# Where in a decoder step the eight window copies from DRAM to DRAM are issued

### What does this kernel compute?

```python
k_alls = [jnp.concatenate([win_k[g], k_d[:, :, g]], axis=1) for g in range(N_GROUPS)]
...
y = x + rmsnorm(swiglu(rmsnorm(x, g_pre_ffn), w_gate_up, w_down), g_post_ffn)
...
win_rows.append(k_alls[g][:, -buf_lens[g]:])   # buf_lens = 128, 512, 2048
win_rows.append(v_alls[g][:, -buf_lens[g]:])
```

### Which lines change?

The eight copies are issued at slabs 118, 130, 142, ... 202 (`S_LATE` is 98) in place of slabs 12, 16, 20, ... 40. What is copied, and by which queue, stays.

```diff
 COPIES = [(x, q) for q in range(4) for x in "kv"]
-COPY_AT = {12 + 4 * n: n for n in range(len(COPIES))}
+COPY_AT = {S_LATE + 20 + 12 * n: n for n in range(len(COPIES))}
```

### What did one profiled run look like?

The page is one execution under the profiler, slowest core; times in us unless marked ns, Lnnn a source line. Parts: engine busy times, 40 slices in busy tenths (PEclk is TensorE's granted clock), DMA queues, the critical chain, the costliest instruction groups (busy, mean ns, idle before and its releaser), DMA issues.

```text
span 952.1 us, 14108 instructions; the slowest of 8 cores (944.1 to 952.1 us)
## 1 busy us (share of the span) xinstructions
PE 722.8 (76%) x6266; PEld 442.4 (46%) x6266; DVE 193.7 (20%) x323; ACT 150.2 (16%) x263; POOL 67.7 (7%) x90
## 2 busy tenths in 40 slices
PE   1799998989888999997577675766666666666565
PEld 0335676778646887773333342333333333333232
DVE  3741333233325133230010200000000000000001
ACT  2320212122313213211210210000000000000010
POOL 2020122001001111000310000000000000000000
PEclk9999999999988999999999899999999999999999
DMA  9999899999999999999999999999999999999994
GB/s 261 331 325 311 257 298 296 315 285 324 321 323 328 330 340 309 325 322 329 310 363 335 341 339 335 343 339 337 337 338 342 335 339 332 342 336 342 337 343 175
DMA packets 49011, 306.27 MB, mean 322 GB/s; under 512 B 6671, under 2 KB 7167, under 8 KB 16191
## 3 DMA queue, kind: packets, MB, share of 16 engines
q1 hardware_dynamic: 38644, 269.28, 84.9%
q0 software_dynamic: 7264, 24.61, 8.4%
q10 hardware_dynamic: 3042, 11.47, 3.5%
HBM read 297.39 MB, written 12.13 MB: 325 GB/s over the span
## 4 chain that ended last, share of the span: by engine, by line
DMA 62%; PE 32%; DVE 2%; ACT 1%; SPq 1%; issue 1%; DVEq 0%; ACTq 0%
DMA raw<-in_w 58%; PE ps L875 8%; PE ps L851 5%; PE ps L853 5%; PE ps L852 4%; PE ps L871 3%; DMA out_kv_own<-v_own 2%; DMA d_bias<-bias_rows 2%; PE ps L1069 1%; PE ps L968 1%; DVE lo L1517 1%; PE ps L972 1%; PE ps L991 1%; SPq L637 1%; ACT hi L1204 0%
## 5 line engine op out<-in xcount | busy, mean ns | idle before, releaser
L875 PE MATMUL ps<-raw,m_st 128*40 128x256 f32 x1664 | 204.0, 390 | 106.7 <-DMA raw<-in_w 102.1
L875 PEld LDWEIGHTS ps<-raw,m_st 128*40 128x40 f32 x1664 | 101.6, 118 | 205.3 <-DMA raw<-in_w 109.3
L875 PE MATMUL ps<-raw,h_own 128*40 128x256 f32 x960 | 123.0, 401 | 12.5 <-DMA raw<-in_w 7.9
L851 PE MATMUL ps<-h_ctx_hi,hi 128*128 128x264 f32 x384 | 114.7, 299 | 11.6 <-DVE lo L1517 8.0
L875 PE MATMUL ps<-raw,hid_st 128*40 128x256 f32 x704 | 84.8, 382 | 44.5 <-DMA raw<-in_w 44.3
L853 PE MATMUL ps<-h_ctx_hi,lo 128*128 128x264 f32 x384 | 111.9, 291 | 0.0
L852 PE MATMUL ps<-h_ctx_lo,hi 128*128 128x264 f32 x384 | 111.8, 291 | 0.0
L875 PEld LDWEIGHTS ps<-raw,h_own 128*40 128x40 f32 x960 | 56.3, 121 | 65.3 <-issue 16.4
L875 PEld LDWEIGHTS ps<-raw,hid_st 128*40 128x40 f32 x704 | 42.5, 116 | 88.1 <-DMA raw<-in_w 45.0
L851 PEld LDWEIGHTS ps<-h_ctx_hi,hi 128*128 128x128 f32 x384 | 75.3, 196 | 16.0 <-DVE lo L1517 9.5
L852 PEld LDWEIGHTS ps<-h_ctx_lo,hi 128*128 128x128 f32 x384 | 75.7, 197 | 0.0
(11 more groups left out here) (290 smaller groups left out, 508.4 us busy)
## 6 DMA issues: line engine op xcount, KB each, us to landing
raw<-in_w SPq DMA_DIRECT2D x251, 1024.0 KB, 32.4
kv<-in_win_k POOLq DMA_DIRECT2D x6, 512.0 KB, 12.4
kv<-in_win_v POOLq DMA_DIRECT2D x6, 512.0 KB, 10.6
out_win_k<-kv ACTq DMA_DIRECT2D x6, 448.0 KB
out_win_v<-kv ACTq DMA_DIRECT2D x6, 448.0 KB, 10.2
x_ctx<-in_x_ctx SPq DMA_DIRECT2D x2, 1056.0 KB, 15.1
out_win_k<-in_win_k ACTq DMA_DIRECT2D x4, 512.0 KB, 9.9
out_win_v<-in_win_v ACTq DMA_DIRECT2D x4, 512.0 KB, 9.9
```

The source lines that it names most:

```text
L851: mm(out, w_hi[:, i, c], h_ctx_hi[:, k, :], start=k == 0, stop=False)
L875: ins = mm(ps[LO * half:LO * half + N, b_, 0:HW], st[:, k, :], w[:, 2 * u + i, HW * half:HW * half + HW], start=k == k0, stop=k == k1 - 1)
```

### How long did it take before?

| | us |
|---|---|
| median of 3 runs (lowest to highest) | 952.07 (948.48 to 960.65) |
| the profiled execution's own time | 953.88 |
| span of its slowest core (of all cores) | 952.1 (944.1 to 952.1) |
| TensorE busy in the span | 722.8 (76%) |
| ScalarE busy in the span | 150.2 (16%) |

### What was predicted before the run?

The prediction took DMA to bound the late part and TensorE, more nearly, the early one. It summed 952 + 12.4 - 5 = 959 us and leaned to 958, with 950 to 968 in 8 of 10 cases.

### What happened to the run time?

Run time went up by 1.2%.

| | before, us | after, us |
|---|---|---|
| median of 4 runs (lowest to highest) | 952.67 (948.48 to 960.65) | 962.23 (960.47 to 964.82) |
| the profiled execution's own time | 953.88 | 960.47 |
| its slowest core (of all cores) | 952.1 (944.1 to 952.1) | 958.7 (953.5 to 958.7) |

The medians differ by 9.6 us. The ratio of the two, taken without executions in which one die ran at a lower granted clock, is 1.0116, with a 95% interval of [1.0081, 1.0151]: about 11 us slower, within the 2% band but clear of the noise.

A forecast was written before the change was run, and what follows sets the result against it.

The forecast's parts named there:

- DMA sets the late pace and TensorE the early one: From 570 to 670 us DMA is always busy at 339 GB/s; from 64 to 184 us TensorE is the nearer bound.
- the copies cost 12.4 us late: Late, the moved 4.19 MB at 339 GB/s add 12.4 us, all on the path to the end.
- its slower side: Late, a copy may cost more than its bytes, as it reads and writes shared memory; at twice the price, 970 us.
- about 5 us come back early: From the early stretch the copies leave, only TensorE's waits for loads come back, about 5 us.
- the 7.1 us that TensorE is not busy: Upper limit on the early gain: TensorE's 7.1 us not busy in the 120 us from 64 to 184 us.
- the wait for split weights: From 64 to 330 us, TensorE waits 7.5 us in three waits for DVE lo, whose chain begins with a load.
- The other side: Freed early DMA time turns wholly into lead: 14 us back against 12.4 paid late, giving 950 us.
- a ring short of weights: Early, the six-buffer ring lacks weights more often than the named waits show, so 14 us come back.

### Why the time came out 11 us slower, and where the prediction missed

The main cause: moved late, the copies go where the DMA stream sets the pace, and there a copy from device memory to device memory costs about twice its bytes; early, where TensorE is nearer to the bound, the same copies cost about half as much. Leaving the eight copies (4.19 MB) out gave 939.0 us (0.9877 of the kernel before); with them early it was 950.7, with them late 962.2. So the late place costs 23 us and the early one 12, each unsure by some 6 us, and the difference is the 11 us of the outcome. (The early and late parts are also timed by two landmarks: the first matmul on slab 104 of the weights, behind the early part, and the first on slab 208, behind all late copies.)

- That DMA sets the late pace and TensorE the early one: this held. TensorE was 90% to 98% busy in the stretches that the copies left, and late the added DMA time showed in full at the end. The fall of TensorE's granted clock late (1.00 to 0.90 in 670 to 770 us) is no cause: with no copies at all it was 0.89 from 540 to 800 us on a core that took 321.5 us from slab 104 to slab 208.
- That the copies cost 12.4 us late, 4.19 MB at 339 GB/s: this term of the sum failed, by a factor of about two. Only the read of each copy done late gave 949.4 us (10 over no copies; 12 by the ratios), only a write of the same size 951.8 us (13 over; 12 by the ratios), both together in the copy 23 over. Between the first matmul of slab 104 and that of slab 208 lay 321.5 us with no copies, 334.9 with reads, 337.0 with writes and 347.1 with copies: 13.4 and 15.5 against 25.6. In 500 to 900 us one core's queues moved 135.94 MB with no copies and 136.05 with the reads. With the copies they moved 131.87, and with the copies' 4.19 MB counted a second time 136.06. Counting what is read and written, 8.39 MB at 339 GB/s, gives 24.7 us. Cutting the copies into 4 KB pieces left the time at 963.3 us, so it is not the length of their runs (16 KB). The prediction had this as its slower side, twice the price and 970 us; the time stayed below that because more came back early than was forecast.
- That about 5 us come back early, and no more than the 7.1 us that TensorE is not busy from 64 to 184 us: this step failed as well; some 12 us came back. Core 5, the slowest before, gained more than most. On it the same 3504 matmuls up to the end of the gates took 431.7 us before and 413.4 after, 18.3 us less. TensorE's idle time fell from 49.0 to 38.2 us; 7.4 of these 10.8 are the wait for split weights (8.0 us before, 0.6 after), which the forecast read as 7.5 and credited with 5. Its busy time fell from 382.67 to 375.20 us, as the matmuls ran at a granted clock of 0.98 in place of 0.96. Neither this nor the idle time beyond the 120 us (from 184 to 330 us TensorE was busy 132.88 us before and 137.73 after) was in the bound, though two of the eight copies were issued at 184.3 and 208.3 us, beyond it. Core 5 of the kernel before:

```profile
64.00:184.00 120.00, 112.87 (x966) 79.29 (x963) 36.28 (x71) 25.86 (x37) 18.89 (x25) 0.96 0.96 295
184.00:330.00 146.00, 132.88 (x1255) 101.16 (x1255) 48.51 (x70) 35.59 (x56) 13.97 (x16) 0.94 0.99 318
...
0.00:431.70 431.70, 382.67 (x3504) 273.00 (x3508) 146.90 (x236) 102.93 (x166) 56.37 (x81) 0.96 0.97 311
```

Core 5 of the kernel after, without the copies; the last stretch ends at the same matmul as above:

```profile
64.00:184.00 120.00, 118.09 (x1048) 84.08 (x1046) 38.60 (x74) 25.64 (x38) 18.52 (x26) 0.99 0.91 297
184.00:330.00 146.00, 137.73 (x1349) 106.40 (x1347) 52.49 (x72) 37.21 (x60) 15.32 (x17) 0.98 0.97 322
...
0.00:413.40 413.40, 375.20 (x3504) 267.56 (x3508) 147.13 (x236) 102.47 (x166) 55.07 (x81) 0.98 0.96 315
```

On core 5 the clock was low in a stretch in which TensorE was kept waiting and full there after the change (160 to 172 us, before and after):

```profile
160.00:172.00 12.00, 8.55 (x63) 7.38 (x60) 2.36 (x3) 2.00 (x2) 0.48 (x1) 0.72 1.01 309
160.00:172.00 12.00, 12.00 (x122) 9.68 (x124) 4.71 (x5) 2.70 (x4) 0.94 (x1) 1.00 0.99 343
```

The clock and the waits changed together; that the waits alone set it was not tried.

- The two misses, 11 us on the late side and some 7 us on the early side, largely cancelled in the sum. So it is luck that the total (958 forecast, 962.2 measured, within the 950 to 968 given) looks better than its terms.
- The other side, that the 14 us of early DMA time turn wholly into lead and give 950 us: nearly as much came back, some 12 us, but the bill late was 23 us and not 12.4. Nor did it come the way that this rival names, a ring short of weights more often than the waits show: up to the end of the gates, core 5 waited 4.0 us for weights directly before and 6.1 after.

What stays open: where inside the memory path the double price is paid. The late stream of the kernel before ran at 338 to 339 GB/s on each of the eight cores. The Trainium skill ("HBM Reference", section Specifications (TRN2)) gives each core of a pair a share of about 358 GB/s. The trace agrees so far as this stream stays below that share, at 95% of it. By the Trainium skill's figure alone, 8.39 MB would be an estimated 23 us. That the memory, and not the DMA engines' own handling of a read joined with a write, is what doubles the price was not tried with a core running alone. The reads and writes also went over rows lying end to end, while the pieces of every copy began 32 KB apart; copies of rows end to end were not tried.

### What carries over to other kernels?

Price a transfer by what it both reads and writes when the loads around it already fill the DMA stream: a copy between two places in device memory then costs about twice its size, and its own queue's rows show only part of that, so read what the other queue lost. An early part in which TensorE is 94% busy and DMA 96% can still be the cheaper place, and what leaving it gives back is not bounded by the idle time of the stretch itself. Here a later wait, for the keys of the attention, fell from 3.8 to 1.3 us on core 5 (other cores had it at 1.3 to 3.5 before), and the granted clock rose together with the fall of the waits. Two terms should be measured apart, by a landmark between the parts, before a good total is trusted.

### What did the runs show of the hardware that was not expected?

- Reading 4.19 MB late cost 13.4 us and writing it 15.5 us between the landmarks of one core; the copy 25.6 us, though its own packets were on the engines for 14.8 us.
- The price was even over the cores late (345.4 to 347.1 us between the landmarks) but not early: slab 104 came 10.1 to 15.2 us sooner on the even cores and 16.0 to 21.7 on the odd ones, which had been some 5 to 7 us behind the even ones before (486.0 to 487.3 against 479.5 to 481.9 us) and no longer were after.
- A transfer whose inner steps lie end to end keeps its long packets: named in 4 KB steps, eight copies still were 384 packets; with real gaps they were 1152.
